# Two transformer blocks in one kernel: another order of work at the two ends of the MLP

### Which function is being tuned?

```python
h2 = rms_norm(x, norm_mlp_g[l])
x = x + jnp.square(jax.nn.relu(h2 @ w_up[l])) @ w_down[l]      # d_ff = 4096, end of block one
...
cos, sin = rope_angles(positions, rot_dim)                      # used in block two only
h = rms_norm_2(x, norm_gain[l])
proj = h @ w_in[l]                                              # start of block two
```

### Which lines change?

On ACT the sines and their two table loads move from before chunk 0 to behind the second relu and square of chunk 0; chunks 0 and 3 are unrolled out of the loop. In the last chunk ACT copies the first two gathered banks into `drained`, DVE's adds 8 to 13 stand ahead of some weight splits, and the drain is cut in pieces among them; adds 14 and 15 stand behind the drain's last piece. PE turns token tiles 0 and 1 after tile 15, and token tiles 2 and 3 after the projection of token tile 1 rather than 0. The order of the gathered banks is another, and POOL's load of the gain row has one more wait.

```diff
-        RES = (pa[:, 0:512], pa[:, 512:1024], pa[:, 1024:1536], pm[:, 0:512], pm[:, 512:1024], pm[:, 1024:1536])
+        RES = (pa[:, 0:512], pa[:, 512:1024], pa[:, 1024:1536], pm[:, 1024:1536], pm[:, 0:512], pm[:, 512:1024])
...
-            a.wait_ge(S["angles"], len(ANGLES))
-            a.activation(sine[:, :, :], A3, ACT.Sin)
-            a.activation(cosine[:, :, :], C3, ACT.Sin).then_inc(S["trig"], 1)
-            a.preload_act_table_set("natural_log_exp_and_others")
...
                 for i in range(4):
                     square(i)
+                    if first and i == 1:
+                        a.wait_ge(S["angles"], len(ANGLES))
+                        a.activation(sine[:, :, :], A3, ACT.Sin)
+                        a.activation(cosine[:, :, :], C3, ACT.Sin).then_inc(S["trig"], 1)
+                        a.preload_act_table_set("natural_log_exp_and_others")
...
                 operand_hi(1, a12)
+                if last:
+                    a.wait_ge(S["t_made"], 4 * c + 4)
+                    a.wait_ge(S["d_lo"], 7 * c + 3)
+                    for u in range(2):
+                        a.activation(drained[:, u], RES[u], ACT.Copy).then_inc(S["r_sum"], 1)
...
-                a.wait_ge(S["tile_free"], T_END1 - TB + t + 1)
+                if t < 2:
+                    a.wait_ge(S["x_drained"], t + 3)
+                else:
+                    a.wait_ge(S["tile_free"], T_END1 - TB + t + 1)
                 norm_rstd(2, t)
...
+            def drain_add(u, r, after):
+                v.wait_ge(S["x_drained"], after)
+                v.tensor_tensor(drained[:, u], drained[:, u], RES[r + u], ALU.add).then_inc(S["r_sum"], 1)
+
+            def drain_to(u, i, j, summed):
+                v.wait_ge(S["r_sum"], summed)
+                x = x_quarter[u][i][j]
+                v.tensor_tensor(x, x, drained[:, u], ALU.add).then_inc(S["x_drained"], 1)
...
+                if last:
+                    add(8, 0, j=0)
+                    v.wait_ge(S["tile_free"], n + 9)
+                    for u in range(2):
+                        drain_to(u, 0, 0, u + 1)
+                    v.wait_ge(S["res_made"], 3 * c + 3)
+                    for u in range(2):
+                        drain_add(u, 4, u + 1)
+                    v.wait_ge(S["x_drained"], 2)
+                    add(9, 1, j=0)
+                    weight_lo(0, 0, b22[:, :, :], c, 6)
+                    add(10, 0, 2, j=1)
+                    operand_lo(2, a22, c, 7)
+                    add(11, 1, 3, j=1)
+                    weight_lo(0, 1, w_sum[:, 0, 4:8], c, 7)
+                    add(12, 0, j=1)
+                    v.wait_ge(S["tile_free"], n + 13)
+                    drain_to(0, 0, 1, 3)
+                    add(13, 1, j=1)
+                    v.wait_ge(S["tile_free"], n + 14)
+                    drain_to(1, 0, 1, 4)
+                    split_lo(g + 2, 1, 0)
+                    token_scale(2, 0)
+                    token_scale(2, 1)
+                    split_lo(g + 2, 1, 1)
+                    token_lo(2, 0)
+                    for u in range(2):
+                        drain_add(u, 2, u + 3)
+                    for u in range(2):
+                        for j in range(2):
+                            drain_to(u, 1, j, u + 5)
+                    v.wait_ge(S["x_drained"], 8)
+                    add(14, 2, j=0, op=ALU.subtract)
+                    token_lo(2, 1)
+                    add(15, 3, j=0, op=ALU.subtract)
+                    token_scale(2, 2)
+                    token_scale(2, 3)
+                    token_lo(2, 2)
+                    return
...
                     made(mm)
+                for u in range(2):
                     token_turn(2, u)
...
-                    if g == G_C and t == 0:
+                    if g == G_C and t == 1:
                         token_turn(2, 2)
                         token_turn(2, 3)
```

More of the change, by code:

```diff
@@ L165, in program @@
         b11, b21 = w_raw[:, 0], w_raw[:, 1]
+        x_quarter = [[[x_res[:, 2 * i + u, 512 * j:512 * (j + 1)] for j in range(2)] for i in range(2)] for u in range(2)]
         (a11, a12), (a21, a22) = [[acts[:, 4 * j:4 * j + 4, 2 * P * i:2 * P * (i + 1)] for j in range(2)] for i in range(2)]
@@ L529, in _ @@
                 gp.dma_start(dst[:], src).then_inc(S["par_landed"], 16)
[L531 to L534, removed]
+            gp.dma_start(row_gain[1][:, :], norm_rows[0:1].broadcast_to([P, DM])).then_inc(S["rows_landed"], 16)
+            gp.wait_ge(S["d_lo"], 7 * CHUNKS - 4)
+            gp.wait_ge(S["t_made"], 4 * CHUNKS)
+            gp.dma_start(row_gain[2][:, :], norm_rows[1:2].broadcast_to([P, DM])).then_inc(S["rows_landed"], 16)
             gp.wait_ge(S["tile_free"], T_END1)
@@ L538, in _ @@
             gp.wait_ge(S["norm_turned"], KT + 2 * TB)
-            gp.memset(causal[:, :], 0.0).then_inc(S["causal0"], 1)
-            gp.wait_ge(S["causal0"], 1)
+            gp.memset(causal[:, :], 0.0).then_inc(S["c0"], 1)
+            gp.wait_ge(S["c0"], 3)
             gp.affine_select(out=causal[:, 384:512], in_=causal[:, 384:512], compare_op=ALU.is_ge, fill=NEG,
@@ L744, in operand_hi, with chunk @@
                 a.activation(op_hi[:, slot], src, ACT.Copy).then_inc(S["a_hi"], 1)
-            def chunk(c):
+            def chunk(c, first=False, last=False):
                 g = G_MLP + 2 * c
@@ L792, in chunk @@
                 split_hi(g + 2, 1, 1, used=n + 12)
-            with a.Fori(0, CHUNKS) as c:
+            chunk(0, first=True)
+            with a.Fori(1, CHUNKS - 1) as c:
                 chunk(c)
+            chunk(CHUNKS - 1, last=True)
             a.preload_act_table_set("natural_log_exp_and_others")
             for t in range(TB):
-                a.wait_ge(S["tile_free"], T_END1 - TB + t + 1)
+                if t < 2:
+                    a.wait_ge(S["x_drained"], t + 3)
+                else:
+                    a.wait_ge(S["tile_free"], T_END1 - TB + t + 1)
                 norm_rstd(2, t)
@@ L1361, in chunk @@
                 operand_lo(0, a21, c, 5)
+                v.wait_ge(S["b21_landed"], 16 * c + 16)
+                v.wait_ge(S["res_made"], 3 * c + 1)
                 v.tensor_tensor(w_sum[:, 0, 4:8], t_two[:, :, :], b21, ALU.subtract).then_inc(S["t_made"], 1)
@@ L1364, in chunk @@
                 operand_lo(1, a12, c, 6)
+                if last:
[37 more added lines that the diff above has]
+                    return
                 weight_lo(0, 0, b22[:, :, :], c, 6)
                 add(8, 0, j=0)
-                if last:
-                    drain(c, 0)
+                operand_lo(2, a22, c, 7)
                 add(9, 1, j=0)
-                operand_lo(2, a22, c, 7)
                 add(10, 0, 2, j=1)
@@ L1376, in chunk @@
                 add(12, 0, j=1)
[L1377 to L1380, removed]
+                split_lo(g + 2, 1, 1)
                 add(13, 1, j=1)
-                if last:
-                    token_scale(2, 0)
-                    split_lo(g + 2, 1, 1)
                 add(14, 2, j=0, op=ALU.subtract)
-                if last:
-                    token_scale(2, 1)
-                    token_lo(2, 0)
                 add(15, 3, j=0, op=ALU.subtract)
[L1390 to L1393, removed]
             chunk(0, first=True)
```

### Where does the old version spend its time?

One profiled execution on the slowest core, in us unless ns is written; L12 is line 12 of the kernel. 1 busy time (PEld: TensorE's weight loads), 2 busy tenths in 40 slices (PEclk: granted clock), 3 DMA queues, 4 the chain that ended last, 5 costly groups with the idle time before them and its releaser, 6 DMA issues.

```text
span 1233.8 us, 15570 instructions
## 1 busy us (share of the span) xinstructions
PE 1215.3 (98%) x5820; PEld 990.2 (80%) x5820; DVE 784.0 (64%) x1226; ACT 637.4 (52%) x926; POOL 72.2 (6%) x148
## 2 busy tenths in 40 slices
PE   8999999999999999999999999999999999999998
PEld 7888888888888888888888888877867777777887
DVE  7736644683654466468476483797579989656671
ACT  7645544654554462554443462546466555566820
POOL 2101110210111021000000000000000000000000
PEclk9999999999999999999999999999999999999999
DMA  6421322332132236214216123124213333635621
GB/s 212 143 80 35 111 68 76 102 99 87 35 111 69 77 103 224 103 35 166 73 52 216 39 102 137 35 86 169 74 65 118 111 131 111 226 116 179 239 69 68
DMA packets 25605, 134.21 MB, mean 109 GB/s; under 512 B 3336, under 2 KB 3512, under 8 KB 12752
## 3 DMA queue, kind: packets, MB, share of 16 engines
q1 hardware_dynamic: 16224, 107.14, 25.2%
q0 software_dynamic: 4720, 16.90, 4.0%
q10 hardware_dynamic: 4608, 9.44, 2.0%
HBM read 121.92 MB, written 11.55 MB: 108 GB/s over the span
## 4 chain that ended last, share of the span: by engine, by line
PE 88%; DVE 9%; issue 2%; ACT 1%; DMA 0%; ACTq 0%; DVEq 0%
PE proj L313 63%; PE proj L1848 6%; PE pm L1848 2%; PE pa L1848 2%; PE pm L1753 1%; PE pa L1764 1%; DVE w_lo L286 1%; PE pa L2038 1%; PE pa L1725 1%; PE pm L1735 1%; DVE idx L1470 1%; PE proj L1774 1%; PE pa L1774 1%; PE pa L2018 1%; PE pa L1744 1%
## 5 line engine op out<-in xcount | busy, mean ns | idle before, releaser
L313 PE MATMUL proj<-h_hi,w_hi 128*128 128x512 f32 (+1 forms) x840 | 328.7, 391 | 2.6 <-ACT acts L753 2.6
L313 PE MATMUL proj<-h_hi,w_lo 128*128 128x512 f32 (+1 forms) x840 | 323.8, 386 | 0.0
L313 PE MATMUL proj<-h_lo,w_hi 128*128 128x512 f32 (+1 forms) x840 | 323.6, 385 | 0.0
L286 DVE TENSOR_TENSOR w_lo<-w_raw,w_hi 128x2048 fp32r<-128x2048 f32 x84 | 191.5, 2288 | 58.4 <-ACT w_hi L280 58.0
L280 ACT ACTIVATE w_hi<-w_raw 128x2048 fp32r<-128x2048 f32 x84 | 159.8, 1913 | 70.5 <-PE proj L1848 48.4
L313 PEld LDWEIGHTS proj<-h_hi,w_hi 128*128 128x128 f32 x840 | 157.9, 188 | 38.0 <-issue 5.0
L313 PEld LDWEIGHTS proj<-h_hi,w_lo 128*128 128x128 f32 x840 | 157.8, 188 | 32.1
L313 PEld LDWEIGHTS proj<-h_lo,w_hi 128*128 128x128 f32 x840 | 158.0, 188 | 31.4 <-issue 1.0
L313 PE MATMUL proj<-w_hi,h_hi 128*128 128x512 f32 (+1 forms) x288 | 112.6, 391 | 0.3 <-issue 0.3
L313 PE MATMUL proj<-w_hi,h_lo 128*128 128x512 f32 (+1 forms) x288 | 111.6, 388 | 0.0
L313 PE MATMUL proj<-w_lo,h_hi 128*128 128x512 f32 (+1 forms) x288 | 111.6, 387 | 0.0
(11 more groups left out here) (461 smaller groups left out, 2112.8 us busy)
## 6 DMA issues: line engine op xcount, KB each, us to landing
w_raw<-in_wall SPq DMA_DIRECT2D x92, 1024.0 KB, 5.0
b<-in_wall SPq DMA_DIRECT2D x8, 1024.0 KB, 6.0
gates<-gate_st ACTq DMA_DIRECT2D x24, 256.0 KB, 2.0
m_all<-gates POOLq DMA_DIRECT2D x2, 1280.0 KB, 6.9
x_res<-in_x ACTq DMA_DIRECT2D x4, 512.0 KB, 5.1
bc<-gate_rows POOLq DMA_DIRECT2D x8, 256.0 KB, 3.5
x_res<-in_x POOLq DMA_DIRECT2D x4, 512.0 KB, 4.2
x<-x_res POOLq DMA_DIRECT2D x1, 2048.0 KB, 7.8
```

Of the source, the lines that this page charges most:

```text
L286: nc.vector.tensor_tensor(w_lo[:, slot, 4 * half:4 * half + 4, :], w_raw[:, half], w_hi[:, slot, 4 * half:4 * half + 4, :], ALU.subtract)\
L313: mm = nc.tensor.matmul(proj[:, bank, 0:cols] if tokens else proj[:, bank, toks], lhsT, rhs, start=(k == 0 and q == 0), stop=(k == kts - 1 ...
```

### How fast was the old version?

| what | value |
|---|---|
| median of 3 runs | 1238.11 us (1236.04 to 1238.44) |
| profiled execution, its time and its span | 1235.99 us, 1233.8 us |
| busy: PE, DVE, ACT | 1215.3 us (98%), 784.0 us (64%), 637.4 us (52%) |
| tile of 12 matmuls in a down product, undisturbed (8 tiles in 21.76 us) | 2.72 us |
| the 12 matmuls from 819.67 us on, behind a wait of 2.5 us | 4.62 us |
| end of the last chunk's sixth gathered bank on PE | 809.0 us |
| first projection of block two, token tile 0: start; tile 2: start | 840.39 us; 852.64 us |
| DVE `token_scale`, `token_lo` (one token tile) | 1.28 us, 1.22 us |
| ACT at the start of the MLP: table load and sines, second load, two weight splits | 1.28 us, 0.5 us, 1.28 us, 3.71 us |

### What did the forecast say?

PE was taken to bound the kernel at both ends of the MLP. 9.8 us go; waits of 6.7 and 5.2 us come, leaving tile 2 1.4 us slower, plus up to 3.8 us of tails: 1242 us, range 1236.5 to 1246.

### Did it help?

About level: a run takes 0.32% more time than it did.

The changed kernel takes 1241.11 us (median of 7 runs, 1240.9 to 1242.06) against 1237.52 us of the kernel before (median of 7 runs, 1236.04 to 1238.44). The ratio is 1.0032 with a 95% interval of 1.0023 to 1.0042: 3.6 us slower. The profiled execution of the changed kernel took 1240.9 us, its span is 1239.1 us, 5.3 us longer than the profiled span before.

What follows compares the result with a forecast made beforehand.

Steps and rivals of the forecast that it cites:

- PE's waits of 2.6 us at the start of the MLP and of 2.5 and 2.8 us in the last chunk: Three waits of PE at both ends of the MLP, said to go with a 1.9 us tail: 9.8 us in all.
- Adds 9 to 13: DVE's adds in the last chunk, said to come 0.6 to 1.8 us ahead of PE, so its waits there go.
- The bank of add 14: Start of block two: the first projection needs the bank add 14 frees, near 839.4 us; PE waits 6.7 us.
- The eviction: ACT's eviction of projection tile 0, needed by tile 2: some 5.2 us no longer covered by tile 1's projection.
- The sum: Projection tile 2 starts 1.4 us later, at 856.6 less 2.6 against 852.64 us, plus up to 3.8 us of slow matmuls.
- both tails: Slow matmuls that may follow each of the two long waits in block two: 1.9 us each, up to 3.8 us.
- The way to the other side: Block two: add 14 and the eviction precede PE's need, about 2 us wait stays, 1230.5 us; faster by over 0.2%: 0.15.

### Why was the prediction right?

The forecast was 1242 us, slower by some 4 us; 1241.11 us was measured, slower by 3.6 us (ratio 1.0032, 1.0023 to 1.0042). The main cause is what the change put between PE and its banks at the start of block two: a wait of 6.61 us ahead of the first projection tile, for the PSUM bank that add 14 frees (DVE's add of tile 14 of the down product into the residual, now behind the drain, the adding of the gathered banks into the residual), and one of 5.24 us ahead of the third, for ACT's eviction of the first (its copy of that tile out of its bank), each with slow matmuls behind it. With the turns (PE's transposes) of token tiles 2 and 3 put back behind the first projection tile, the second wait fell to 0.25 us and the kernel took 1233.80 us; with adds 14 and 15 ahead of the drain, the first fell to 2.24 us and it took 1236.71 us; with both it took 1230.19 us, where the kernel before took 1237.87 us in the same series.

Point by point:

- *PE's waits of 2.6 us at the start of the MLP and of 2.5 and 2.8 us in the last chunk go.* Right. None is left in the changed kernel. The sines moved alone made the kernel 2.2 to 5.0 us faster (1233.71 against 1237.87 us), its profiled span 2.3 us shorter.
- *Adds 9 to 13 are done 0.6 to 1.8 us before PE asks for their banks.* Right: in the trace they end 0.7 to 1.8 us ahead of the tiles that need the banks (add 10 ends at 816.29 us and its bank's next tile starts at 816.97; add 13 at 823.37, its next at 825.13), and from 806.25 us to the end of tile 15 PE has no wait.
- *The bank of add 14 costs 6.7 us.* Measured 6.61. The order of work on DVE behind the last early add (two weight splits, two scales, a token split, two bank adds, four drains, the add) was known from the diff, and its durations from the profile before. Both ends of the wait came about 0.4 us earlier than forecast, so that its length held.
- *The eviction costs 5.2 us.* Measured 5.24. Both the old and the new kernel need about 6 us on ACT from the start of the split behind the turn of token tile 2 to the end of the eviction (5.99 and 5.97 us). The old kernel ran a projection tile of 5.0 us in that time, and the change took that tile away.
- *Each of the two waits may bring slow matmuls, 1.9 us each, up to 3.8 us in all.* Right in kind, the size near by two errors that offset each other. The 1.9 us set 4.62 us, counted to the end of the last of 12 matmuls, against 2.72 us from start to start; from start to start the 12 took 4.44 us (819.67 to 824.11), which is 1.7 us lost. Behind the first wait of the changed kernel, tiles 0 and 1 took 11.69 us, where two undisturbed tiles behind a turn take 10.11 us (842.12 to 852.23 us in the kernel with both edits): 1.6 us more. Behind the second, the 96 matmuls from 855.29 us on took 23.51 us where 21.14 us were usual: 2.4 us more. Together 4.0 us. That any would come was less sure than it looked: in the kernel before, the 2.6 and the 2.8 us waits had none behind them. The Trainium skill, page "TensorE: Matmul & The Clock Gate", section "What's actually happening", says that TensorE's clock has two levels, 1.2 GHz when idle and 2.4 GHz when busy. The trace agrees on the levels: behind the waits matmuls of 456 columns start 0.38 us apart, 1.2 columns per ns, at a granted clock of 0.50, and later 0.21 us apart, 2.2 columns per ns, at 1.00.
- *The sum.* The forecast had the third projection tile start 1.4 us later than before, without slow matmuls, and 5.2 us lost in all with both tails. By the trace it starts 2.65 us later, of which 1.6 us are slow matmuls, so 1.0 us without them; and the transposes behind the four tiles from there start 5.0 us later (878.79 against 873.79 us). So the full 5.2 us fits the trace, while the time rose by 3.6 us. The profiled executions differ by 4.9 us (1240.90 against 1235.99 us; 5.3 us by their spans), and the one of the kernel before was one of its shortest: 20 runs of it have spans from 1233.8 us (granted clock 0.999) to 1237.4 us (0.996), while all 7 of the changed kernel stand at 0.994. Where those longer runs lose clock is not shown; the kernel with the sines alone moved shows one place where it can be, 1.2 us of slow matmuls behind the wait for the first scaled token tile, which the trace before has not. That the point, 1242 us, lies within 1 us is in part luck: counted from 1238.11 us, the parts give some 1243 us with both tails in full and some 1239.5 us with none, and the point was set between them, though both tails came.
- *The way to the other side, 1230.5 us, if neither the bank nor the eviction is waited for.* It did not come about in the change as made. With the second wait taken out and the first cut to 2.25 us the kernel took 1230.19 us. So its price was close, though that kernel also has 0.9 us of waits for the scales and about 1.5 us of slow matmuls, which the forecast left out.

### What carries over to other kernels?

An instruction moved earlier on a busy engine moves others later: follow each of those to the buffer it frees and to the engine that asks for it next. When a chain of work on another engine is about as long as the piece of work that covers it, moving that piece ahead of the chain's start exposes nearly all of the chain, here 5.24 of 6.0 us for one changed condition. When two orders of work are changed at once, time each with the other fixed: the sines alone gained, and the order at the other end of the same change lost more.

### What did the runs show of the hardware that was not expected?

The length of a wait of TensorE did not tell how many slow matmuls would follow. Behind a wait of 2.24 us 8 matmuls ran slow, behind one of 6.61 us 9 in the changed kernel, and behind one of the same 6.61 us 12 in the kernel with the early turns. In the kernel before, a wait of 2.49 us was followed by slow matmuls (8 of the next 12, which took 4.44 us instead of 2.72), while one of 2.60 us was followed by 144 at the usual pace (32.93 us) and one of 2.79 us by none that were slow either. In the kernel with the sines alone moved, a wait of 2.49 us at that last place was followed by slow ones. The slow matmuls need not stand right behind the wait: behind the 2.25 us wait in the kernel with both edits, the first six ran at a granted clock of 1.00, and the next nine at 0.50.
